# Triangle products of the second passes as pairs of 64-row matmuls in two turns

## The diff under test

`tri` has a third argument, the turn. In each turn it makes one matmul over rows 0 to 63 and one over rows 64 to 127 of the triangle, into the two banks of the pair; in the second turn the banks are swapped, so that each bank gets both halves. All of a step's first turns go ahead of its second turns. A second turn waits on the semaphore `tri_rdy` until the first turn of the same pair has ended; `arg_rdy` is counted by the second turn alone.

```diff
+        tri_rdy = T.sem("b_tri_rdy")
...
-            def tri(s, x):
+            def tri(s, x, turn):
+
                 stp = steps[s]
                 z = second_pass_banks(s)
-                for g in (2 * x, 2 * x + 1):
-                    ins = e.matmul(cols(z[:, g * 512:(g + 1) * 512], 1, stp["half"]), lhsT=negTri,
-                                   rhs=cols(LW[:, s % RS, g * 512:(g + 1) * 512], 1, stp["half"]), start=False, stop=True, skip_group_check=True)
+                if turn == 1:
+                    e.wait_ge(tri_rdy, 2 * s + x + 1)
+                for r in range(2):
+                    g = 2 * x + (r + turn) % 2
+                    rows = slice(r * 64, (r + 1) * 64)
+                    ins = e.matmul(cols(z[:, g * 512:(g + 1) * 512], 1, stp["half"]), lhsT=negTri[rows, :],
+                                   rhs=cols(LW[rows, s % RS, g * 512:(g + 1) * 512], 1, stp["half"]), start=False, stop=True, skip_group_check=True)
                 return ins
...
                     for x in range(2):
-                        tri(s, x).then_inc(arg_rdy, 1)
+                        tri(s, x, 0).then_inc(tri_rdy, 1)
+                    for x in range(2):
+                        tri(s, x, 1).then_inc(arg_rdy, 1)
```

## The program it belongs to

```python
z = jnp.einsum('bhqd,bhkd->bhqk', qb, k, preferred_element_type=jnp.float32) * scale
visible = (kpos[None, :] < qp[:, None]) & key_ok[None, :]
log_1m = jnp.where(visible, jax.nn.log_sigmoid(-z), 0.0)
later = lax.cumsum(log_1m, axis=3, reverse=True) - log_1m
w = jnp.where(visible, jnp.exp(jax.nn.log_sigmoid(z) + later), 0.0)
return jnp.einsum('bhqk,bhkd->bhqd', w.astype(v.dtype), v,
                  preferred_element_type=jnp.float32)
```

## The kernel as it stood

| what | before |
|---|---|
| time, median of 3 | 1820.72 us (1817.86 to 1823.42) |
| profiled execution, span of the slowest core | 1818.7 us |
| spans of the 8 cores | 1801.2 to 1818.7 us |
| mean granted TensorE clock of the cores | 0.975 to 0.983 |
| TensorE matmul, busy | 1678.2 us (92%), 14192 instructions |
| ScalarE, busy | 1397.7 us (77%), 1681 instructions |
| VectorE, busy | 529.8 us (29%), 790 instructions |
| share of the chain that ended last: PE, ACT, issue | 54%, 27%, 12% |

### One profiled run, no edit

The page is one execution under the profiler, slowest core; times in us unless marked ns, Lnnn a source line. Parts: engine busy times, 40 slices in busy tenths (PEclk is TensorE's granted clock), DMA queues, the critical chain, the costliest instruction groups (busy, mean ns, idle before and its releaser), DMA issues.

```text
span 1818.7 us, 38814 instructions; the slowest of 8 cores (1801.2 to 1818.7 us)
## 1 busy us (share of the span) xinstructions
PE 1678.2 (92%) x14192; PEld 741.9 (41%) x14192; DVE 529.8 (29%) x790; ACT 1397.7 (77%) x1681; POOL 403.0 (22%) x557
## 2 busy tenths in 40 slices
PE   3699999999999989999999999999999999999996
PEld 1344444443444334334333334344333344344435
DVE  2356766655000020223213223123124031222312
ACT  1456666544333699999999999999999999999990
POOL 2223332223443130012111112121002021122322
PEclk9899999999999899999999999999999999999998
DMA  9744656324664384476678575687437385777794
GB/s 199 204 142 146 168 151 162 102 83 82 119 116 95 100 178 123 116 146 119 162 176 141 138 159 123 162 166 145 120 91 148 107 165 155 143 158 133 161 193 89
DMA packets 264629, 253.89 MB, mean 140 GB/s; under 512 B 132896, under 2 KB 223136, under 8 KB 264320
## 3 DMA queue, kind: packets, MB, share of 16 engines
q0 software_dynamic: 138800, 94.14, 30.8%
q1 hardware_dynamic: 124928, 156.98, 30.0%
q10 hardware_dynamic: 720, 0.29, 0.1%
HBM read 241.13 MB, written 42.21 MB: 156 GB/s over the span
## 4 chain that ended last, share of the span: by engine, by line
PE 54%; ACT 27%; issue 12%; DMA 5%; DVE 1%; ACTq 0%; POOL 0%; POOLq 0%; DVEq 0%; SPq 0%
PE ps L83 23%; ACT b_LW L1422 18%; PE b_Z L1085 9%; PE b_Z L1159 6%; ACT b_LW L1415 6%; PE b_Z L1119 4%; PE b_Z L1179 3%; PE b_Z L1170 3%; DMA xs<-hT 3%; PE psr L83 1%; PE b_Z L1128 1%; PE b_Z L1090 1%; DMA b_V<-v_d 1%; DMA Wk<-w_in 1%; PE lg L339 1%
## 5 line engine op out<-in xcount | busy, mean ns | idle before, releaser
L1415 ACT ACTIVATE b_LW<-b_Z 128x1024 bf16<-128x1024 f32 (+1 forms) x592 | 542.0, 987 | 33.7 <-PE b_Z L1085 16.5
L1422 ACT ACTIVATE b_LW<-b_Z 128x1024 bf16<-128x1024 f32 (+1 forms) x592 | 522.0, 975 | 13.8 <-PE b_Z L1128 13.5
L1085 PE MATMUL b_Z<-b_QT,b_KT 64*128 64x256 bf16 (+1 forms) x4736 | 411.9, 270 | 66.3 <-ACT b_LW L1415 32.9
L1085 PEld LDWEIGHTS b_Z<-b_QT,b_KT 64*128 64x128 bf16 x4736 | 161.3, 94 | 352.2 <-issue 342.9
L1128 PE MATMUL b_Z<-b_LW,b_cb 128*128 128x512 bf16 (+1 forms) x1184 | 293.8, 371 | 0.0
L1345 DVE CAST b_CS<-b_Z 128x512 bf16<-128x512 f32 (+1 forms) x127 | 79.2, 624 | 448.3 <-PE b_Z L1119 448.3
L83 PE MATMUL ps<-xwo,wt 128*128 128x512 bf16 x896 | 197.9, 381 | 4.3 <-ACT fo L693 3.6
L1021 POOL TENSOR_TENSOR f_mg<-f_m 128x512 bf16<-128x512 f32 (+1 forms) x40 | 41.9, 1047 | 599.6 <-DVE f_m L1312 598.7
L1159 PE MATMUL b_Z<-b_LW,b_V 128*64 128x256 bf16 (+1 forms) x2368 | 162.3, 281 | 8.4 <-DMA b_V<-v_d 6.5
L1128 PEld LDWEIGHTS b_Z<-b_LW,b_cb 128*128 128x128 bf16 x1184 | 92.0, 98 | 126.7 <-issue 59.4
L1347 DVE TENSOR_TENSOR b_CS<-b_Z,b_base 128x512 bf16<-128x512 f32 x152 | 105.0, 691 | 126.5 <-PE b_Z L1119 126.5
(11 more groups left out here) (103 smaller groups left out, 1433.4 us busy)
## 6 DMA issues: line engine op xcount, KB each, us to landing
b_KT<-kt_d SPq DMA_DIRECT2D x138, 512.0 KB, 4.8
b_V<-v_d SPq DMA_DIRECT2D x69, 512.0 KB, 6.2
xs<-hT SPq DMA_DIRECT2D x15, 2048.0 KB, 12.0
f_wr<-w_br POOLq DMA_DIRECT2D x37, 256.0 KB, 7.6
v_d<-vo POOLq DMA_DIRECT2D x65, 128.0 KB, 2.9
kt_d<-kto POOLq DMA_DIRECT2D x64, 128.0 KB, 2.0
g_d<-fo POOLq DMA_DIRECT2D x64, 128.0 KB, 2.1
f_wr<-w_out POOLq DMA_DIRECT2D x32, 256.0 KB, 7.3
```

The costliest lines, as they stand in the source:

```text
L1085: ins = e.matmul(z[:, c0 + lo:c0 + 256], lhsT=KT[rh * 64:(rh + 1) * 64, sl, pp * 512 + j * 128:pp * 512 + (j + 1) * 128], rhs=QT[rh * 64:( ...
L1415: e.activation(out=cols(LW[:, s % RS, x * 1024:(x + 1) * 1024], 2, half), in_=cols(first_pass_bank(x), 2, half), func=AF.Softplus).then_in ...
L1422: e.activation(out=cols(LW[:, s % RS, x * 1024:(x + 1) * 1024], 2, half), in_=cols(second_pass_banks(s)[:, x * 1024:(x + 1) * 1024], 2, ha ...
```

## Forecast, written ahead of the run

It took TensorE and ScalarE to run at the same pace in second passes, 1.84 us a step. 1820.7 + 6 (TensorE's wait) + 5 (batch starts) gave about 1832 us; it predicted 1831, range 1820 to 1856.

## Measured

Run time went up by 1.4%.

The changed kernel took 1849.98 us (median; 1820.14 us before, measured beside it). The ratio is 1.0143, with a 95% interval of 1.0122 to 1.0164: slower, by about 26 us.

A forecast was written before the change was run, and what follows sets the result against it.

The forecast's parts named there:

- The overlap of the pairs and the gap before the scores: In second passes, 64-row matmuls stream the same columns if pairs overlap, 0.88 us; the 0.09 us gap may go.
- The wait on TensorE in full steps: Second passes: second turn at 0.48 to 0.55 us instead of 0.44; scores at 0.99; 0.02 us in 296 steps, 6 us.
- The batch starts: First step of 17 batches: ScalarE already waits, first exponential at 0.90 instead of 0.60 us, 17 x 0.30 = 5 us.
- In a batch this is covered by the work queued on ScalarE: Inside a batch, after its first step: the first exponential's later start, 0.90 instead of 0.60 us, is hidden by queued work.
- The half steps: Second passes: no term of their own; the same 0.02 us a step was taken for all 296 steps.
- a case in which the gap stays and the wait shows in full: Second passes: the gap before the scores remains and the second turn's wait is not hidden; 30 us are added.

## Review

### Why the prediction had the direction right and the size wrong

The cause of the slower kernel is the wait between the two turns. It hands the first bank pair to ScalarE 0.33 us later in each step (the first exponential starts 1.03 us after the triangle, 0.70 before). With the same pairs, but neither wait nor swap of banks, the kernel was only 0.35% slower than before, and the second passes 1.6 us longer instead of 21.1; with a later release alone (the four matmuls of 128 rows kept, their two pairs in the other order, both handed over at the end) it was 2.1% slower. The times below are means over the eight cores of a profiled execution, for the first 16 of the 17 batches; a full step computes all columns, a half step half of them.

- **The overlap of the pairs and the gap before the scores: right.** The prediction said that 64-row matmuls stream the same columns in pairs and that the gap of 0.09 us before the 64-row scores may go. Without the wait, triangle to scores took 0.87 us instead of 0.97. The Trainium skill, page TensorEngine Tiling (Array Packing), section Key Properties, says that a change of the tiling mode drains TensorE; this trace agrees, as the gap went when triangle and scores had the same 64 rows.
- **The wait on TensorE in full steps: right.** It was put at 0.99 us from triangle to scores and 0.02 us a step. It measured 0.987, and with exponentials too short to hold TensorE up a step took 1.861 us against 1.840. Over the full steps that is 4.8 us; 6 were forecast for all steps.
- **The batch starts: right.** 0.30 us was forecast for each of 17; the first exponential of a pass started 0.30 us later on average, counted from the load of ScalarE's table at the start of the pass: 4.9 us in 16 batches.
- **"In a batch this is covered by the work queued on ScalarE": wrong, the step that failed.** Nothing was queued ahead of a step's first exponential. In the kernel before it started 0.70 us after its triangle in every full step, just as at the start of a batch, where ScalarE had been waiting; that ScalarE showed no idle time came from exponentials 1.02 us long that start every 0.92. So the later release moved every exponential, and with it the return of the banks. PSUM holds two steps: the scores write a step's banks again two steps on, and in none of the kernels did they start less than 0.14 us after the end of its second exponential. Before, that distance was 0.40 us, so there was 0.26 us of room, and the release came 0.33 us later. In the changed kernel the distance is 0.15 us, and the ring sets the pace: 1.03 us from the triangle to the first exponential, 1.94 to the end of the second, 0.14 to the scores and 0.66 from there to the triangle are 3.77 for two steps, 1.885 each. A step took 1.888. Shorter exponentials, which change the ring and not TensorE's order, brought it back to 1.861. So the ring costs 0.027 us a step, 6.1 us.
- **The half steps: put at the same 0.02 us, wrong.** The first four steps of each of the 8 query pairs have half the columns, so a wait of the same kind has less to hide behind. The triangle and the scores after it in such a step, before and in the changed kernel:

```profile
1141.05 0.61 PE L1128 MATMUL b_Z<-b_LW,b_cb 128*128 128x256 bf16 x4
1141.59 0.40 PE L1085 MATMUL b_Z<-b_QT,b_KT 64*128 64x128 bf16 x8
```

```profile
1158.03 0.85 PE L1134 MATMUL b_Z<-b_LW,b_cb 64*128 64x256 bf16 x8
1158.72 0.41 PE L1086 MATMUL b_Z<-b_QT,b_KT 64*128 64x128 bf16 x8
```

  That is 0.69 instead of 0.54 us. In the eight batches the half steps took 5.3 us more, and 0.3 us more with the pairs and without the wait.
- **The clock: left out.** The first passes, which the change doesn't touch, took 6.0 us more (605.8 against 599.8), while their time at the lower granted clock rose from 50.0 to 70.4 us.

Together the second passes have 4.9 us from batch starts, 5.3 from half steps and 10.9 from full steps (4.8 of TensorE's own wait and 6.1 of the ring): 21.1 us. With the 6.0 of the first passes they make 27.1 of the 27.2 us by which the mean core is later. The sum of the prediction was 11; the ring, the half steps and the clock, of about equal size, are what it lacked. It had also given 30 us for a case in which the gap stays and the wait shows in full. That this is near the measured outcome is luck: the gap went, and triangle to scores in full steps grew by 0.02 us, not by 0.11.

How the clock adds to it: the row below is the start of a first pass before, on core 1, by windows (busy time of PE, PEld, DVE, ACT and POOL, granted clock, DMA share, GB/s):

```profile
1521.31:1525.31 4.00, 3.88 (x48) 2.03 (x48) 0.00 (x0) 3.28 (x6) 0.00 (x0) 1.00 0.37 120
1525.31:1529.31 4.00, 4.00 (x55) 2.12 (x52) 1.87 (x4) 2.60 (x6) 0.00 (x0) 1.00 0.42 122
```

and the same batch of the changed kernel, on the same core:

```profile
1537.92:1541.92 4.00, 3.88 (x35) 1.88 (x36) 0.00 (x0) 3.05 (x5) 0.00 (x0) 0.69 0.36 119
1541.92:1545.92 4.00, 4.00 (x46) 1.78 (x44) 0.85 (x2) 2.17 (x4) 0.00 (x0) 0.88 0.11 15
```

TensorE had stood idle 1.75 us ahead of its first work in these windows, for the last exponential, and 1.96 us in the changed kernel. After the longer wait the granted clock is 0.69 and 0.88, below full speed, where it had been 1.00. Work that TensorE alone sets is then slower: the four matmuls of an output projection in that stretch took 1.89 us,

```profile
1540.86 1.89 PE L1185 MATMUL b_Z<-f_mg,f_wr 128*128 128x512 bf16 x4
```

and 1.04 us before. The time at 1.2 GHz is (1 - granted clock) x 2 x length. Over six kernels (before, changed, both with shorter exponentials, the later release, the pairs without the wait), first passes and low-clock time go up together: from 594.6 us with 29.9 at 1.2 GHz to 610.6 with 82.5, which is 0.30 us for each us at 1.2 GHz, and the changed kernel's 6.0 for 20.4 is 0.29. The waits at the batches' ends rise in nearly the same order (1.54 to 2.18 us), but not strictly: with shorter exponentials the changed kernel waited 1.74 us and had 61.2 us at the low clock, the kernel before 1.75 and 50.0. Pass by pass the link is closer. Of the 136 pairs of one first pass on one core in both kernels, 60 had the same time at 1.2 GHz within 1 us, and their lengths agree (median difference 0.00 us); 60 had more, 4.0 us on average, and took 1.22 us longer; 16 had less, 4.8 us, and were 1.31 us shorter. So the first passes got longer where the clock was lower and only there; that the longer wait alone called the low clock forth was not tried by itself.

### What to carry to other kernels

Ask of a later hand-over not only whether the receiver has work queued, but how far the buffers go round: add up the ring from one hand-over through the receiver and back to the buffer's next use, and compare it with the steps it holds. Here 0.26 us of room in a ring of two steps was all there was. An engine without idle time need not have a queue: look whether its next work starts a fixed time after its release. Splitting a product to win 0.1 us of engine time is lost when the halves must wait for each other's end, as here the end of a matmul came much later (0.38 us after its start) than the start of the next one (0.22).

### What was unexpected of the hardware

- Pairs of 64-row matmuls on two banks cost nothing in TensorE's time: eight took 1.04 us, as four of 128 rows. What they cost is order: the Trainium skill, page TensorEngine Tiling (Array Packing), section Restrictions and Gotchas, says that row tiles can't access the same PSUM bank at once and that software must see to it; no run here tries what happens otherwise. Here seeing to it, by a wait on the first turn's end, put the second turn's first matmul 0.54 us after the first turn's, instead of 0.44 without the wait.
- A stretch that the change leaves alone got 6 us longer through TensorE's granted clock, at the two levels of 1.2 and 2.4 GHz: 20 us more at the lower one, behind waits that were 0.2 us longer. Where one pass on one core had the same time at the lower level in both kernels, it took the same time (median difference 0.00 us in 60 passes).
